# FoX values in two chunks of 512 weight columns, and a new order of the weight chunks

### What is the reference?

```python
def mixer_sublayer(x, w_in, b_fgate, w_gla_g2, b_gla_g2, gla_norm_g, w_br_fox, w_br_gla, w_o):
    B, S, _ = x.shape
    proj = x @ w_in
    fq, fk, fv, ff, gq, gk, gv, gg1, gog, zf, zg = jnp.split(proj, SPLIT_POINTS, axis=-1)
    fox = fox_attention(fq.reshape(B, S, FOX_HEADS, FOX_HEAD_DIM),
                        fk.reshape(B, S, FOX_HEADS, FOX_HEAD_DIM),
                        fv.reshape(B, S, FOX_HEADS, FOX_HEAD_DIM), ff, b_fgate)
    log_a = jax.nn.log_sigmoid((gg1 @ w_gla_g2 + b_gla_g2).astype(jnp.float32)) / GLA_GATE_NORMALIZER
    gla = gla_attention(...)
    gla = rms_norm(gla, gla_norm_g).reshape(B, S, GLA_VAL_DIM) * jax.nn.silu(gog)
    merged = jax.nn.sigmoid(zf) * (fox @ w_br_fox) + jax.nn.sigmoid(zg) * (gla @ w_br_gla)
    return merged @ w_o
...
        x = layer_norm(ALPHA * x + mix, ln1_g[l], ln1_b[l])
        ch = peer_sublayer(x, peer_wq[l], peer_subkeys[l], peer_u[l], peer_v[l])
        x = layer_norm(ALPHA * x + ch, ln2_g[l], ln2_b[l])
```

### What does the change do?

The order of the chunks and of the steps behind them is another. A FoX-value unit was two 128-token blocks of 256 columns in a PSUM bank; now it is one block of 512 columns, and a wide chunk takes four pieces (each 256 rows by 512 columns) in one go. The buffers of its four split pieces are released together at its end, and the time at which a piece is split follows from that. Slots that were released after the second last value pieces (`kv_near_end`) now wait for the last (`kv_used`).

```diff
--- before.py
+++ after.py
@@ -45,8 +45,8 @@
 
 
 ORDER = [(chunk[:-1], int(chunk[-1])) for chunk in """
-    gk0 gk1 gq1 gq0 fk0 fq1 fq0 fq2 fq3 fv0 gog0 gog1 gog2 gog3 fk1 gv0 gv1 gv2 gv3 fv1 zg0 zg1 fk2 zg2 zg3 bg3 bg2
-    fv2 bg0 bg1 zf0 zf1 zf2 zf3 fk3 fv3 bf0 bf1 bf2 bf3 wo0 wo1 wo2 wo3 wq0 wq1 wq2 wq3 wq4 wq5 wq6 wq7""".split()]
+    gk0 gk1 gq1 gq0 fk0 fq1 fq0 fq2 fq3 fk1 gog0 gog1 gog2 gog3 gv0 gv1 fv0 fv1 gv2 gv3 zg0 zg1 fk2 zg2 zg3 bg3 bg2
+    fk3 bg0 bg1 zf0 zf1 fv2 fv3 zf2 zf3 bf0 bf1 bf2 bf3 wo0 wo1 wo2 wo3 wq0 wq1 wq2 wq3 wq4 wq5 wq6 wq7""".split()]
 BY_KEY, BY_ROW, WHOLE = ("gk", "fk"), ("fv",), "wq"
 AT = {chunk: n for n, chunk in enumerate(ORDER)}
 
@@ -75,11 +75,11 @@
 
 BEHIND = {
     "gk0": "misc0", "gk1": "misc_fold0", "gq0": "pre0", "fk0": "gq_fold0", "fq0": "gla_decay0", "fq2": "x_lo0",
-    "fv0": "gla_scores0 fq_fold0", "gog2": "gla_tokens0", "gog3": "scores0 scores1 exp0 exp1", "fk1": "probs0 probs1",
-    "gv0": "values0 values1 scores2", "gv1": "scores3 exp2 exp3", "gv3": "gla_norm0 gates0", "fv1": "probs2 probs3",
-    "zg0": "values2 values3", "fk2": "gla_turn0", "zg2": "scores4 scores5 exp4 exp5", "zg3": "gates1",
-    "fv2": "probs4 probs5", "bg0": "values4 values5", "zf3": "gates2", "fk3": "scores6 scores7 exp6 exp7",
-    "fv3": "probs6 probs7", "bf0": "values6 values7", "bf3": "merged_turn0 merged_turn1",
+    "fk1": "gla_scores0 fq_fold0", "gog2": "gla_tokens0", "gog3": "scores0 scores1 exp0 exp1",
+    "gv1": "probs0 probs1 scores2 scores3 exp2 exp3", "fv1": "values0 values1 probs2 probs3", "gv2": "values2 values3",
+    "gv3": "gla_norm0 gates0", "zg1": "gla_turn0", "fk2": "scores4 scores5 exp4 exp5", "zg3": "gates1",
+    "bg3": "probs4 probs5", "fk3": "scores6 scores7 exp6 exp7", "fv3": "values4 values5 probs6 probs7",
+    "zf2": "values6 values7", "zf3": "gates2", "bf3": "merged_turn0 merged_turn1",
     "wo2": "wo_fold0 wo_fold1", "wo3": "wo_fold2 wo_fold3 x10", "wq1": "peer_scores0 x1_rows0",
     "wq6": "peer_scores1 peer_scores2", "wq7": "peer_scores3",
 }
@@ -100,7 +100,7 @@
             unit = unit_of(name, i, blk)
             begun.setdefault(unit, len(begun))
             first.setdefault(unit, n)
-            last[unit] = n
+            last[unit] = n if name not in BY_ROW else 2 * AT[name, i] + blk
     return begun, first, last
 
 
@@ -123,12 +123,24 @@
 KEY_VALUE = [n for n, (name, _, _) in enumerate(PIECE_ORDER) if name in BY_KEY + BY_ROW]
 PART_OF = {n: j for j, n in enumerate(KEY_VALUE)}
 KV_END = KEY_VALUE[-1] + 1
-KV_NEAR_END = KEY_VALUE[-3] + 1
 SPLIT = 4
 AHEAD = 3
-EARLIER = {("fv", 2): 1}
-SPLIT_AT = [[n for n in KEY_VALUE[2:] if max(n // 2 - AHEAD - EARLIER.get(ORDER[n // 2], 0), 0) == chunk]
-            for chunk in range(len(ORDER))]
+
+
+def parts_used(n):
+
+    name, i, _ = PIECE_ORDER[n]
+    return 2 * AT[name, i - i % 2] + 4 if name in BY_ROW else n + 1
+
+
+def split_at(n):
+
+    j = PART_OF[n]
+    freed = parts_used(KEY_VALUE[j - SPLIT]) if j >= SPLIT else 0
+    return max(n // 2 - AHEAD, (freed + 1) // 2 - 1, 0)
+
+
+SPLIT_AT = [[n for n in KEY_VALUE[2:] if split_at(n) == chunk] for chunk in range(len(ORDER))]
 
 
 ZF_END, BG_END, SCORED = (2 * max(AT[unit] for unit in AT if unit[0] == name) + 2 for name in ("zf", "bg", "fk"))
@@ -147,8 +159,7 @@
 SLOTS += [(84 + 4 * s, behind_step("gla_turn"), "gla_turned") for s in range(2)]
 SLOTS += [(108, BG_END, "bg_used"), (184, ZF_END, "zf_used"), (200, ZF_END, "zf_folded")]
 SLOTS += [(kb, SCORED, "scored") for kb in (0, 4, 8, 12, 188)]
-SLOTS += [(kb, KV_NEAR_END, "kv_near_end") for kb in (152, 156, 168, 172)]
-SLOTS += [(kb, KV_END, "kv_used") for kb in (160, 164, 176, 180, 40, 44)]
+SLOTS += [(kb, KV_END, "kv_used") for kb in (152, 156, 168, 172, 160, 164, 176, 180, 40, 44)]
 SLOT_KB = [kb for kb, _, _ in SLOTS]
 
 
@@ -417,7 +428,7 @@
         def _(sp):
             def after(n):
 
-                if n == 2 * AT["fv", 0] + 1:
+                if n == 2 * AT["fk", 1] + 1:
                     sp.wait_ge(S["lo_made"], ROWS_END)
                     sp.dma_start(RRAW[:, :, :], x_rows.rearrange("(b p) d -> p b d", p=P)).then_inc(S["rows_loaded"], 16)
                 if n == 2 * AT["wq", 1] + 1:
@@ -480,8 +491,6 @@
                     sp.wait_ge(S["fold_done"], len(FOLD))
                 elif SLOTS[PLACE[n]][2] == "scored":
                     sp.wait_ge(S["s_full"], PAIRS)
-                elif SLOTS[PLACE[n]][2] == "kv_near_end":
-                    sp.wait_ge(S["piece_used"], KV_NEAR_END)
                 elif SLOTS[PLACE[n]][2] == "kv_used":
                     sp.wait_ge(S["piece_used"], KV_END)
                 sp.dma_start(raw[PLACE[n]][:, :], w_pieces[n, :, :]).then_inc(raw_loaded[PLACE[n]], 16)
@@ -558,7 +567,7 @@
                 loaded(act, n)
                 j = PART_OF[n]
                 if j >= SPLIT:
-                    act.wait_ge(S["piece_used"], KEY_VALUE[j - SPLIT] + 1)
+                    act.wait_ge(S["piece_used"], parts_used(KEY_VALUE[j - SPLIT]))
                 act.activation(hi[j % SPLIT][:, :], raw[PLACE[n]][:, :], ACT.Copy).then_inc(S["hi_made"], 1)
 
 
@@ -809,21 +818,18 @@
                                            start=(k == 0 and part == 0), stop=(k == KD - 1 and part == 2))
                 mm.then_inc(S["piece_used"], 1)
 
-            def by_row(name, i):
-
-                for pair in range(2):
-                    bank = unit_bank((name, 2 * i + pair), 2 * AT[name, i])
-                    for t2 in range(2):
-                        last = pair == 1 and t2 == 1
-                        t = slice((2 * pair + t2) * P, (2 * pair + t2 + 1) * P)
-                        for k in range(KD):
-                            s = PART_OF[2 * AT[name, i] + k // 4] % SPLIT
-                            c = slice(k % 4 * COLS, (k % 4 + 1) * COLS)
-                            for part, (w, x) in enumerate(((hi, XH), (hi, XL), (lo, XH))):
-                                mm = pe.matmul(bank[:, t2 * COLS:(t2 + 1) * COLS], x[:, k, t], w[s][:, c],
-                                               start=(k == 0 and part == 0), stop=(k == KD - 1 and part == 2))
-                            if last and k % 4 == 3:
-                                mm.then_inc(S["piece_used"], 1)
+            def by_row(name, wide):
+
+                first = 2 * AT[name, 2 * wide]
+                for b in range(TB):
+                    bank = unit_bank((name, TB * wide + b), FIRST_PIECE[name, TB * wide + b])
+                    for k in range(KD):
+                        s = PART_OF[first + k // 2] % SPLIT
+                        c = slice(k % 2 * HALF, (k % 2 + 1) * HALF)
+                        for part, (w, x) in enumerate(((hi, XH), (hi, XL), (lo, XH))):
+                            mm = pe.matmul(bank[:, :], x[:, k, b * P:(b + 1) * P], w[s][:, c], start=(k == 0 and part == 0),
+                                           stop=(k == KD - 1 and part == 2))
+                    mm.then_inc(S["piece_used"], 1)
 
             OPERAND = {"gq": XS, "fq": XS, "gog": XS, "zf": XS, "zg": XS, "bf": FS, "bg": GS, "wo": MS}
 
@@ -971,7 +977,7 @@
                     mm.then_inc(S["t_full"], 1)
                 elif name == "values":
                     pe.wait_ge(S["pt_made"], i + 1)
-                    pe.wait_ge(S["fv_made"], 2 * (i // 2 + 1))
+                    pe.wait_ge(S["fv_made"], TB * (i // 4 + 1))
                     for kb in range(TB):
                         for e in range(2):
                             r, head = slice(e * OWN, (e + 1) * OWN), fox_head(i, e)
@@ -1059,9 +1065,9 @@
                 elif name in BY_KEY:
                     by_key(n, name, i, half)
                 elif name in BY_ROW:
-                    if half == 0:
+                    if (i % 2, half) != (1, 1):
                         continue
-                    by_row(name, i)
+                    by_row(name, i // 2)
                 elif name == WHOLE:
                     own_whole(n, name, i, half)
                     if (i, half) == (1, 0):
@@ -1131,9 +1137,8 @@
                 c = slice(i * HALF, (i + 1) * HALF)
                 if name == "fv":
                     bank = wait_unit(dve, (name, i))
-                    chunk, pair = i // 2, i % 2
-                    dve.tensor_copy(FV[:, 2 * pair:2 * pair + 2, chunk * COLS:(chunk + 1) * COLS],
-                                    bank[:, :].rearrange("p (t c) -> p t c", t=2)).then_inc(S["fv_made"], 1)
+                    wide, b = i // TB, i % TB
+                    dve.tensor_copy(FV[:, b, wide * HALF:(wide + 1) * HALF], bank[:, :]).then_inc(S["fv_made"], 1)
                 elif name in ("gog", "zf", "zg"):
                     if FOLD[name, i] == 0:
 
@@ -1474,8 +1479,17 @@
     wq = arr("peer_wq").reshape(D, 2, HEAD_GROUPS, COLS).transpose(0, 2, 1, 3).reshape(D, PEER_HEADS * COLS)
     weights = {"fq": fq, "fk": fk, "fv": fv, "gq": gq, "gk": gk, "gv": gv, "gog": gog, "zf": zf, "zg": zg,
```

(13 more changed lines are left out.)

### What does the profiler show before the change?

One profiled execution on the slowest core, in us unless ns is written; L12 is line 12 of the kernel. 1 busy time (PEld: TensorE's weight loads), 2 busy tenths in 40 slices (PEclk: granted clock), 3 DMA queues, 4 the chain that ended last, 5 costly groups with the idle time before them and its releaser, 6 DMA issues.

```text
span 451.0 us, 5844 instructions; the slowest of 8 cores (444.5 to 451.0 us)
## 1 busy us (share of the span) xinstructions
PE 336.9 (75%) x2298; PEld 216.2 (48%) x2298; DVE 213.3 (47%) x486; ACT 116.3 (26%) x205; POOL 75.7 (17%) x91
## 2 busy tenths in 40 slices
PE   6899999999989999989989286173834434545543
PEld 3686789877877696778656151021211101111110
DVE  2532698230550405121237079999744434444463
ACT  3536851333650625231322032111000000000001
POOL 3000000000000000000006501171733234434000
PEclk9999999999999999999999665785967688676568
DMA  6999549792799699995995999999999999999992
GB/s 195 318 333 330 165 134 286 239 292 64 208 320 369 198 325 297 326 341 156 303 361 202 315 329 339 346 345 333 341 348 336 335 327 344 340 340 342 348 327 85
DMA packets 28911, 130.62 MB, mean 290 GB/s; under 512 B 3570, under 2 KB 3762, under 8 KB 21076
## 3 DMA queue, kind: packets, MB, share of 16 engines
q0 software_dynamic: 9792, 67.11, 43.5%
q1 hardware_dynamic: 17620, 60.81, 41.8%
q10 hardware_dynamic: 1472, 2.33, 2.2%
HBM read 129.94 MB, written 0.29 MB: 289 GB/s over the span
## 4 chain that ended last, share of the span: by engine, by line
PE 48%; DMA 30%; DVE 9%; issue 5%; another core or an unknown queue 3%; ACT 2%; POOL 1%; SPq 0%; POOLq 0%; DVEq 0%; ACTq 0%
DMA gathered<-in_uv_tab,expert 17%; PE bank L791 12%; PE bank L842 12%; PE bank L823 8%; DMA piece_raw<-in_w_pieces 7%; DMA gathered<-in_uv_tab,row_of_u_and_v 6%; PE bank L858 3%; PE bank L1095 3%; PE bank L935 3%; PE bank L867 2%; DVE u_products L1417 2%; DVE piece_lo L1108 1%; PE bank L808 1%; PE bank L887 1%
## 5 line engine op out<-in xcount | busy, mean ns | idle before, releaser
L1095 PE MATMUL bank<-gathered,select 128*64 128x512 f32 x256 | 83.8, 817 | 87.6 <-DVE select L1428 87.5
L541 POOL DMA_INDIRECT gathered<-in_uv_tab,expert x60 | 63.9, 1065 | 331.7 <-DVE expert L1359 233.7
L1417 DVE CUSTOM_DVE_ANT_0 u_products<-gathered,x_rows 128x1024 f32<-128x1024 f32 x64 | 77.1, 1225 | 59.8 <-DMA gathered<-in_uv_tab,expert 58.2
L1095 PEld LDWEIGHTS bank<-gathered,select 128*64 128x64 f32 x256 | 23.1, 189 | 149.0 <-DVE select L1428 101.3
L762 ACT ACTIVATE coefficients<-u_dots 128x4 f32<-128x4 f32 x16 | 3.3, 205 | 142.0 <-DVE u_dots L1417 136.6
L1108 DVE TENSOR_TENSOR piece_lo<-piece_raw,piece_hi 128x1024 fp32r<-128x1024 f32 x20 | 24.1, 1222 | 31.6 <-ACT piece_hi L562 31.5
L823 PE MATMUL bank<-piece_hi,xT_hi 128*128 128x256 f32 x128 | 36.6, 286 | 0.0
L823 PE MATMUL bank<-piece_lo,xT_hi 128*128 128x256 f32 x128 | 36.2, 283 | 0.0
L823 PE MATMUL bank<-piece_hi,xT_lo 128*128 128x256 f32 x128 | 36.2, 283 | 0.0
L842 PE MATMUL bank<-piece_raw,x_ownT 128*64 128x256 f32 x288 | 32.9, 381 | 0.0
L791 PE MATMUL bank<-xT_hi,piece_hi 128*128 128x512 f32 x80 | 31.6, 395 | 0.0
(11 more groups left out here) (253 smaller groups left out, 468.4 us busy)
## 6 DMA issues: line engine op xcount, KB each, us to landing
piece_raw<-in_w_pieces SPq DMA_DIRECT2D x104, 512.0 KB, 12.7
xT_raw<-in_xT SPq DMA_DIRECT2D x4, 512.0 KB, 10.5
x_rows_raw<-in_x_rows SPq DMA_DIRECT2D x1, 2048.0 KB, 19.5
c_rows<-c_scratch ACTq DMA_DIRECT2D x16, 128.0 KB, 9.2
subkeysT<-in_subkeys SPq DMA_DIRECT2D x1, 1024.0 KB, 11.1
gathered<-in_uv_tab,expert POOLq DMA_INDIRECT x60, 26.6
x_own_rows<-in_x_own SPq DMA_DIRECT2D x2, 256.0 KB, 10.0
w_misc<-in_w_small SPq DMA_DIRECT2D x1, 256.0 KB, 10.4
```

Source lines behind the costliest of these rows:

```text
L541: pool.indirect_dma_start(out=tiles[n % TILES][:, :], out_offset=None, in_=uv_tab, in_offset=bass.IndirectOffsetOnAxis(ap=place, axis=0)). ...
L1095: mm = pe.matmul(PS[0][half * OWN:(half + 1) * OWN, :], sel[b % 2][:, k - first, :], tiles[n % TILES][:, D + half * HALF:D + (half + 1) * ...
L1417: dve.tensor_tensor_reduce(out=u_junk[n % 2][:, :], in0=tiles[n % TILES][:, 0:D], in1=X1[:, :], scale=1.0, scalar=0.0, op0=ALU.mult, op1=A ...
```

### How fast was the old version?

| | before |
|---|---|
| median of 3 runs | 452.76 us (452.0 to 454.23) |
| the profiled execution's own time | 452.79 us |
| its span, slowest core | 451.0 us |
| TensorE matmul (PE) busy | 336.9 us, 75% |
| VectorE (DVE) busy | 213.3 us, 47% |
| ScalarE (ACT) busy | 116.3 us, 26% |
| moved by DMA | 130.62 MB, mean 290 GB/s |

### What was expected?

TensorE sets the time up to about 240 us, then expert gathers keep the DMA engines full. Savings of 3.5 us against 4.6 us added give about 1 us slower, halved for overlap: 453.0 us, within 449.0 to 456.5.

### What happened to the run time?

The kernel now needs 3.5% more time.

The changed kernel took 469.35 us (median of 10 runs, 467.5 to 472.55), the kernel before 452.97 us beside it (451.61 to 454.52). The ratio is 1.0354, 95% interval 1.0325 to 1.0384: slower, by about 16 us.

What follows compares the result with a forecast made beforehand.

Steps and rivals of the forecast that it cites:

- the sum: All savings and added waits on TensorE ahead of the gathers: 3.5 us saved, 4.6 us added, about 1 us slower.
- the matmul term: FoX-value chunks: two wide chunks at 44.6 us instead of 46.8 us of TensorE matmuls, 2.2 us saved.
- the price of waiting for the pieces: Before a wide value chunk begins, all four value pieces must be split: perhaps 0.5 us added.
- a wait of 1.33 us for the copy of the values: TensorE's existing wait for the copy of the values, behind late weights, should go: 1.33 us saved.
- 0.7 us each for two new ones: Values 0 and 4, directly behind the last wide bank, each wait about 0.7 us for its copy, an estimate.
- The first softmax: 3.8 us from score matmul to last normalised row, hidden afterwards by two own-token chunks of 1.88 us together: about 1.5 us left.
- the keys: Scores 4 and 5 now stand directly behind their key chunk, which costs TensorE 1.22 us.
- What passes to the end: What TensorE saves or loses ahead of the first expert gather arrives at the end nearly whole.
- The bound of 5 us: At most 5 us to be had, since the stretch holds only some 2.5 us of idle TensorE.

### Why was the prediction wrong?

The prediction said 453.0 us, in a range of 449.0 to 456.5: a sum of about 1 us of loss, halved for overlap. The kernel took 469.35 us against 452.97, ratio 1.0354 (1.0325 to 1.0384).

**The main cause was not in the sum.** The gated GLA rows pass ScalarE and VectorE (fold, squares, root, gate, product) before TensorE can turn, that is transpose, them. The change moves that turn from behind the third FoX key chunk to behind two gate chunks. Between the GLA norm and the turn there stood a value chunk, two own-token chunks and a key chunk before, about 26 us of TensorE work with 11 to 12 us in each big chunk; afterwards two own-token chunks, 3.6 us together. The rows were ready 20.7 us ahead of the turn before; now they came late, behind the split of a key piece and with two table loads of 1.28 us in their own chain. TensorE waited 6.8 us, and the key chunk behind the wait took 13.67 us in place of 11.12, at a granted clock of 0.80. The prediction had no term for this. With that one step put back behind the key chunk, TensorE reached the merge of the branches 9.7 us earlier (of 14.6 us lost), the first gather 9.4 us earlier (of 15.5), the key chunk took 11.14 us at clock 1.00, and the ratio was 1.0214 (1.0177 to 1.0251).

**The wide chunks: the matmul term was about right, the price of waiting for the pieces was mis-sized.** A wide chunk multiplies 512 moving columns at a time in place of 256. The prediction gave 2.2 us for that. Measured at full clock it is 2.4 us: 22.04 us a wide chunk against 23.22 us for two narrow ones. But each of its four weight pieces must first be split into two parts by ScalarE and VectorE, a wide chunk starts only when all four are, and it holds the four pairs of buffers for 22 us. The prediction took 0.5 us for that; the trace has 3.4 us, 1.7 and 1.8 us ahead of the two chunks. On two of eight cores, the slowest among them, the first wide chunk also ran at a lower clock (0.93) and took 23.6 us. The prediction counted a wait of 1.33 us for the copy of the values as saved, and 0.7 us each for two new ones behind the wide chunks; the old one stood on four of eight cores only, and the new ones took 0.9 us, once or twice a core. With narrow chunks in the new order the waits for the splits and the copies were gone and the merge came 3.6 us earlier, at a ratio of 1.0268 (1.0237 to 1.03): the wide form is a loss here. With both parts undone 12.4 of the 14.6 us came back.

**The first softmax and the keys: right in kind, and partly by luck.** The prediction put 1.5 us of waiting on the first softmax, whose steps on VectorE and ScalarE had only two own-token chunks to cover them after the change, and 1.22 us on the scores of the third key chunk, which now stood directly behind it. The trace has 0.8 us for the softmax and a second 1.2 us for the keys. The softmax term misread its row: 1.88 us is one own-token chunk (16 matmul records), not two; two took 3.67 us behind the scores. Nor does its working give 1.5: the rows give 3.7 us of softmax, and less 1.88 that is 1.9. Read rightly, the softmax of 3.7 us would hardly have shown; it did because ScalarE and VectorE split value pieces first and VectorE took up the scores 1.6 us late, at 95.36 us. Moving these steps behind the big chunks as well (a kernel at ratio 1.0157) took their waits away, but the wait for the splits grew from 3.4 to 5.3 us, and at the merge only 0.4 us were gained over moving the turn alone: the splits still ended last ahead of each wide chunk.

**The late loads were overlooked.** The core's own rows and the norm's columns are loaded in the same queue as the weights, behind the second chunk of the expert queries. They were issued 4.5 us ahead of the merge of the branches before, 2.4 us ahead of it afterwards, and the first residual sum started 10.0 us after the merge instead of 7.9. With narrow chunks and the turn moved back, loading them one weight chunk further ahead brought it from 10.3 to 7.7 us, about 1 us of that up to the first gather.

**What passes to the end: right.** The prediction said that a loss ahead of the gathers arrives nearly whole. The first gather started 15.5 us later, the last step 15.6 us.

**The bound of 5 us was one-sided.** TensorE had only some 2.5 us of idle time in the stretch, so little was to be gained; the prediction priced its losses within the same few us. An engine that hardly waits says that every step behind it is covered, and the same fact leaves everything to be lost when the steps are moved.

### What carries over to other kernels?

When a schedule puts steps of other engines behind chunks of matmuls, list for each moved step what it waits for and how long that chain takes on the other engines, and compare it with the TensorE work that now lies between; two own-token chunks of 1.8 us don't cover what a key chunk of 11 us covered. A wait can cost the matmuls behind it too: here 2.5 us of lower clock on top of 6.8. Wider moving operands save issue time, but ask what must be complete before the wide loop may start and how long it holds its buffers.

### What did the runs show of the hardware?

On the slowest core of the changed kernel the granted clock fell to 0.50 in the course of the wait of 6.8 us and stayed there for the first five microseconds of the next chunk, which took 13.67 us in place of 11.12; on the eight cores that chunk took 12.3 to 13.8 us behind waits of 6.4 to 7.3 us. Shorter waits lowered it on some cores only: the first wide chunk stands behind waits of about 0.3, 0.5 and 1.7 us within 5 us, and it took 23.6 us on two of eight cores, in the kernel with the turn moved on one of eight (23.67 us), and 22.0 us on the others. An fp32r matmul of 512 moving columns came every 0.230 us (22.04 us for 96), one of 256 columns every 0.121 us (23.22 us for 192). ACT_TABLE_LOAD took 1.28 us, with 0.01 us from its end to the next activation.
